# Prompt attention on eight cores: two heads' values stationary in two column tiles, turned probabilities moving

**Trace summary.** The page is one execution under the profiler, slowest core; times in us unless marked ns, Lnnn a source line. Parts: engine busy times, 40 slices in busy tenths (PEclk is TensorE's granted clock), DMA queues, the critical chain, the costliest instruction groups (busy, mean ns, idle before and its releaser), DMA issues. The chain is left out here.

```text
span 845.8 us, 13204 instructions; the slowest of 8 cores (822.4 to 845.8 us)
## 1 busy us (share of the span) xinstructions
PE 730.7 (86%) x4882; PEld 686.9 (81%) x4882; DVE 523.0 (62%) x996; ACT 460.6 (54%) x836; POOL 179.0 (21%) x266
## 2 busy tenths in 40 slices
PE   4489977599839599897879999999799999999995
PEld 4469877598839499895458989999799999999995
DVE  3543786468618599857369783448466666644542
ACT  5513444247719567897735556566565555534430
POOL 1264544245404067562000010000100000000000
PEclk9889999789969599998889999999899999999998
DMA  8847669657682656634627230000184555555521
GB/s 258 256 94 80 82 91 97 87 82 93 103 106 65 191 142 185 178 101 137 164 61 233 45 76 1 26 2 1 41 292 148 180 174 174 180 176 176 172 92 53
DMA packets 45743, 103.52 MB, mean 122 GB/s; under 512 B 10624, under 2 KB 25136, under 8 KB 45040
## 3 DMA queue, kind: packets, MB, share of 16 engines
q1 hardware_dynamic: 42832, 94.90, 46.6%
q0 software_dynamic: 2848, 7.79, 3.3%
HBM read 88.13 MB, written 13.42 MB: 120 GB/s over the span
## 5 line engine op out<-in xcount | busy, mean ns | idle before, releaser
L643 PE MATMUL vacc<-vw_hi,vhi 128*128 128x352 f32 (+1 forms) x272 | 92.0, 338 | 10.4 <-DVE vlo L832 10.4
L643 PE MATMUL vacc<-vw_lo,vhi 128*128 128x352 f32 (+1 forms) x272 | 90.9, 334 | 0.0
L643 PE MATMUL vacc<-vw_hi,vlo 128*128 128x352 f32 (+1 forms) x272 | 90.7, 333 | 0.0
L2058 PE MATMUL facc<-fa_hi,fw_hi 128*128 128x272 f32 x256 | 74.4, 291 | 0.0
L2058 PE MATMUL facc<-fU_hi,fw_hi 128*128 128x272 f32 x256 | 74.2, 290 | 0.0
L2058 PE MATMUL facc<-fa_hi,fw_lo 128*128 128x272 f32 x256 | 74.1, 289 | 0.0
L2058 PE MATMUL facc<-fU_hi,fw_lo 128*128 128x272 f32 x256 | 74.1, 289 | 0.0
L2058 PE MATMUL facc<-fU_lo,fw_hi 128*128 128x272 f32 x256 | 73.7, 288 | 0.0
L2058 PE MATMUL facc<-fa_lo,fw_hi 128*128 128x272 f32 x256 | 73.7, 288 | 0.0
L1164 PE MATMUL kacc<-kx_hi,kw_hi 128*128 128x416 f32 x160 | 60.2, 376 | 14.8 <-DVE kw_lo L1222 11.1
L2174 DVE TENSOR_TENSOR fw_lo<-fw_raw,fw_hi 128x1024 fp32r<-128x1024 f32 x42 | 51.4, 1224 | 34.4 <-ACT fw_hi L2130 34.4
(11 more groups left out here) (292 smaller groups left out, 1993.5 us busy)
## 6 DMA issues: line engine op xcount, KB each, us to landing
fw_raw<-w_blocks SPq DMA_DIRECT2D x42, 512.0 KB, 3.9
S_all<-w_blocks SPq DMA_DIRECT2D x30, 512.0 KB, 4.0
vraw<-x_tiles SPq DMA_DIRECT2D x17, 512.0 KB
DTn<-x_groups SPq DMA_DIRECT2D x40, 208.0 KB, 3.3
values<-vz POOLq DMA_DIRECT2D x16, 352.0 KB, 15.6
keys<-late SPq DMA_DIRECT2D x20, 208.0 KB, 2.0
pV<-values SPq DMA_DIRECT2D x4, 1024.0 KB, 14.2
vraw<-w_queries SPq DMA_DIRECT2D x7, 512.0 KB
```

What stands on the lines that cost most here:

```text
L643: mm = pe.matmul(acc[u % 3][0:rows, 0:HALF_Z], xs[i % 2][:, c, 0:rows], ws[:, c, cols], start=(c == 0 and j == 0), stop=(c == DC - 1 and j ...
L2058: mm = pe.matmul(acc[u % ACC][:, 0:T], w[s % WR][:, c, :], a, start=first and i == 0, stop=last and i == 2)
```

**Timings so far.**

- time of the kernel, median of 3 runs: 861.82 us (854.53 to 893.18)
- profiled execution, slowest core's span: 845.8 us (cores 822.4 to 845.8)
- PE busy: 730.7 us (86%), 4882 instructions
- DVE busy: 523.0 us (62%)
- ACT busy: 460.6 us (54%)
- L1755, products of turned probabilities, PE: 60.3 us, x464, and x160 from the third buffer
- prompt attention within the span: about 435 to 604 us

**Reference program.**

```python
# group A: one value head va (64 wide) for all 8 heads
logits = jnp.einsum('bqhd,bqkd->bqhk', qa, k_sel) * (DH_A ** -0.5) - slopes * dist
p = jax.nn.softmax(where(valid, logits, -inf), axis=-1)
o_a = jnp.einsum('bqhk,bqkd->bqhd', p, v_sel)
# group B: two maps for each head
p = jax.nn.softmax(where(adm, logits, -inf), axis=-1)
o_b = jnp.einsum('bhql,blhe->bqhe', p[:, :, 0] - lam * p[:, :, 1], vb)
...
h = h + concatenate([o_a, subln(o_b)], -1) @ w_o
```

**Patch.** The jobs go in pairs. In group A a pair is two heads: the values of a key block are stationary, 64 columns of the array for each of the two heads (output partitions 0 to 63 and 64 to 127), and the turned probabilities of each head move, 128 columns. The output comes out turned, with the head's values on partitions and the queries as columns, so it is written straight into `OT`, and group A's four output transposes of a tile and their eviction fall away. The inverses of the sums have to be spread over partitions for that: a small matmul with the identity, a copy to SBUF, and a VectorE product instead of a scaling. A pair's turns run two block groups ahead of its products (four turns at the start of a pair), both heads' last short blocks share one bank and one eviction, and there are four buffers of turned probabilities instead of three. Group B's arithmetic stays as it was. ScalarE does the two softmaxes of the next pair after the second and the fourth eviction of the present one.

The diff, cut to its core:

```diff
-    XB, AHEAD = 4, 4
+    PAIRS = JOBS // 2
+    A_PAIRS = H_A // 2
+    XB, NPT = 4, 4
...
+    def is_a(p):
+        return p % PAIRS < A_PAIRS
+    def steps_of(p):
+        G = groups[p // PAIRS]
+        return [(u, k) for k in range(G - 1) for u in range(2)] + [(2, G - 1)] if is_a(p) else [(1, k) for k in range(G)]
...
-        O = S_all[:, STREAM_AT:STREAM_AT + D_MODEL]
-        PTr = [OT[:, 4 * i:4 * i + 4, P:2 * P] for i in range(2)]
-        PTr.append(sb("PTr", [P, 4, P]))
+        O = S_all[:, STREAM_AT:STREAM_AT + H_B * DV_B]
+        PT = [S_all[:, STREAM_AT + H_B * DV_B:STREAM_AT + H_B * DV_B + 4 * P].rearrange("p (j q) -> p j q", j=4),
+              OT[:, 4:8, P:2 * P], sb("PT", [P, 4, P])[:, :, :]]
+        PT_early, PT_late = OT[:, 0:4, P:2 * P], DTn[:, 0:4 * P].rearrange("p (j q) -> p j q", j=4)
+        LATE_FROM = steps_before(PAIRS)
+        RS = [sb(f"RS{i}", [P, P]) for i in range(2)]
...
+            free, use = [], {}
+            def bank(kind, n, sem_value):
+                use[kind, n] = len(free)
+                free.append(sem_value)
+            for p in range(NP):
+                for i in range(len(steps_of(p))):
+                    if is_a(p) and i == len(steps_of(p)) - 1:
+                        bank("r", a_before(p), (s_rc, a_before(p) + 1))
+                    n = steps_before(p) + i
+                    bank("p", n, (s_pt, n + 1))
+                if finishes_after(p) is not None:
+                    bank("f", finishes_after(p), (s_fc, finishes_after(p) + 1))
+            return free, use
...
+            def turn(p, u, k):
+                t = p // PAIRS
+                n = step_index(p, u, k)
+                bank = claim("p", n)
+                for side in range(2) if is_a(p) and k == groups[t] - 1 else (u,):
+                    for j in range(4 * k, min(4 * k + 4, nb[t])):
+                        rows, place = block_rows(t, j), j - 4 * k
+                        if is_a(p) and k == groups[t] - 1:
+                            place = side
+                        tr = pe.transpose(bank[0:rows, place, :], X[(2 * p + side) % XB][:, j * P:j * P + rows], idn[:, :])
+                tr.then_inc(s_tr, 1)
+            def products_a(p, k):
+                t, pv, last = p // PAIRS, PV[p % 2], groups[p // PAIRS] - 1
+                if p % PAIRS == 0 and k == 0:
+                    for part in s_va if t else s_va[0:1]:
+                        pe.wait_ge(part, 16)
+                if k == 0 and p >= 2:
+                    pe.wait_ge(s_out, p - 1)
+                pe.wait_ge(s_pt, step_index(p, 1, k) + 1)
+                for j in range(4 * k, min(4 * k + 4, nb[t])):
+                    rows = block_rows(t, j)
+                    for u in range(2):
+                        n = step_index(p, u, k)
+                        turned = turned_at(n)[0:rows, u if k == last else j - 4 * k, :]
+                        mm = pe.matmul(pv[u * DH:(u + 1) * DH, 0:P], V[0:rows, j, 0:DH], turned,
+                                       start=(j == 0), stop=(j == nb[t] - 1))
+                        if j == min(4 * k + 4, nb[t]) - 1 and (u == 1 or k < last):
+                            mm.then_inc(s_pvg, 1)
...
+            def spread_inverses(p):
+                bank = claim("r", a_before(p))
+                pe.wait_ge(s_ri, p + 1)
+                for u in range(2):
+                    i = (2 * p + u) % 4
+                    mm = pe.matmul(bank[u * DH:(u + 1) * DH, 0, :], ri[:, i:i + 1].to_broadcast([P, DH]), idn[:, :],
+                                   start=True, stop=True)
+                mm.then_inc(s_rm, 1)
+            def apply_a(p):
+                G = groups[p // PAIRS]
+                units = later_units(p)
+                pe.wait_ge(s_ex, 2 * p + 2)
+                for k in range(min(2, G - 1)):
+                    for u in range(2):
+                        turn(p, u, k)
+                for k in range(G):
+                    if k + 2 == G - 1:
+                        spread_inverses(p)
+                        turn(p, 1, k + 2)
+                    elif k + 2 < G - 1:
                         for u in range(2):
+                            turn(p, u, k + 2)
+                    products_a(p, k)
+                    for unit in units[k:k + 1] if k < G - 1 else units[k:]:
+                        logits(*unit)
...
-                def transposes(k):
-                    bank = free_bank()
-                    for j in range(4 * k, min(4 * k + 4, nb[t])):
-                        rows = block_rows(t, j)
-                        tr = pe.transpose(bank[0:rows, j - 4 * k, :], X[g % XB][:, j * P:j * P + rows], idn[:, :])
-                    tr.then_inc(s_tr, 1)
-                def products(k):
-                    n = groups_before(g) + k
-                    if m == 0 and k == 0:
-                        for part in s_va if t else s_va[0:1]:
-                            pe.wait_ge(part, 16)
-                    if m == H_A + 1:
-                        pe.wait_ge(s_v[k], 16)
-                    if k == 0 and done >= 2:
-                        pe.wait_ge(s_out, done - 1)
-                    pe.wait_ge(s_pt, n + 1)
-                    for j in range(4 * k, min(4 * k + 4, nb[t])):
-                        rows = block_rows(t, j)
-                        mm = pe.matmul(pv[:, 0:size], PTr[n % 3][0:rows, j - 4 * k, :], V[0:rows, j, a:a + size],
-                                       start=(j == 0), stop=(j == nb[t] - 1))
-                    mm.then_inc(s_pvg, 1)
...
-                transposes(0)
-                for k in range(1, groups[t]):
-                    transposes(k)
-                    some_logits(k - 1)
-                    products(k - 1)
-                some_logits(slots - 2)
-                products(groups[t] - 1)
-                some_logits(slots - 1)
...
+            def take_inverses(p):
+                n = a_before(p)
+                act.wait_ge(s_rm, n + 1)
+                if p >= 2:
+                    act.wait_ge(s_out, p - 1)
+                act.activation(RS[n % 2][:, :], TP[bank_use["r", n] % 2][:, 0, :], ACT.Copy).then_inc(s_rc, 1)
...
-            for g in range(NG):
-                t, m = divmod(g, JOBS)
-                if m == 1 and t > 0:
-                    finish(t - 1)
-                take(g)
-            finish(TN - 1)
-            act.wait_ge(s_fc, 2 * TN)
+            for p in range(NP):
+                n = len(steps_of(p))
+                if is_a(p):
+                    for i in range(n):
+                        if i == n - 1:
+                            take_inverses(p)
+                        take_turned(p, i)
+                        if i in (1, 3):
+                            softmax(2 * p + 2 + (i > 1))
+                else:
+                    softmax(2 * p + 2)
+                    for i in range(n):
+                        if i == 2:
+                            softmax(2 * p + 3)
+                        take_turned(p, i)
+                if finishes_after(p) is not None:
+                    finish(finishes_after(p))
+            act.wait_ge(s_fc, TN)
...
+            def output_a(p):
+                t, c = divmod(p, PAIRS)
+                dve.wait_ge(s_pvg, steps_before(p + 1))
+                dve.wait_ge(s_rc, a_before(p) + 1)
+                dve.tensor_tensor(OT[:, c, t * P:(t + 1) * P], PV[p % 2][:, 0:P], RS[a_before(p) % 2][:, :], ALU.mult)\
+                    .then_inc(s_out, 1)
...
-            for g in range(NG):
-                t, m = divmod(g, JOBS)
-                first_map = m >= H_A and halves[t] > 1
-                if m % 2 == 0 and first_map:
-                    invert_sums(g)
-                    combine(g)
-                if g + 3 < NG:
-                    take(g + 3)
-                if m % 2 == 0 and not first_map:
-                    invert_sums(g)
-                if g > 0 and applied(g - 1):
-                    finish(g - 1)
-                if FAR_EARLY + g < CLOSE:
-                    choice.close(dve, far, FAR_EARLY + g)
-            finish(NG - 1)
+            for p in range(NP):
+                if is_a(p):
+                    take(2 * p + 3)
+                    invert_sums(p)
+                else:
+                    invert_sums(p)
+                    combine(p)
+                    take(2 * p + 3)
+                finish(p - 1)
+                take(2 * p + 4)
+                if FAR_EARLY + p < CLOSE:
+                    choice.close(dve, far, FAR_EARLY + p)
+            finish(NP - 1)
```

More of the change, by code:

```diff
@@ L1566, in attend_prompt, with steps_before, step_index, a_before @@
     groups = [-(-b // 4) for b in nb]
-    NG = TN * JOBS
+    NG, NP = TN * JOBS, TN * PAIRS
     SLOPE = SLOPE_A + [s for s in SLOPE_B for _ in range(2)]
-    def applied(g):
-        return g % JOBS < H_A or g % 2 == 1
+    W = H_A * DH
+    def is_a(p):
[3 more added lines that the diff above has]
```

(186 more changed lines are left out.)

87 lines of the change are left out of this document (31 added, 56 removed).

**Predicted.** TensorE was taken to bound the prompt attention; with tiles side by side -22 + 19 + 4 - 4 = about -3 us, likeliest 863 us, range 846 to 886 us; faster by over 2% 0.14, within 2% 0.56, slower 0.30.

**After the run.** The edit cost 2.5% of the run time.

The changed kernel takes 879.61 us (median of 4 runs, 874.01 to 893.45) against 877.5 us for the kernel before in the same set, whose own runs lie between 854.53 and 901.0 us. Those medians hold disturbed runs; the ratio is formed without them: 1.0253 times the time before, 95% interval 1.018 to 1.0326. The change made the kernel slower; the interval lies wholly above 1, but its lower end does not reach 2%. The prediction expected next to no change: 3 us less by its sum, 863 us as the likeliest time. The median fell inside its range of 846 to 886 us, but the loss was not foreseen.

What follows compares the result with a forecast made beforehand.

Steps and rivals of the forecast that it cites:

- what was to pay for the waits: Group A's products in the prompt attention: 416 records side by side give back 22 us; some 4 us of gaps fall away.
- That TensorE bounds the prompt attention: Prompt attention: TensorE sets the pace, busy 20.00 of 20.00 us from 520 to 540, while ScalarE works 10.79 us.
- That the two tiles run side by side and save 22 us: Group A's 416 products fall to about 0.055 us each, giving back 22 us; held somewhat likelier than tiles in series.
- That four turns in a row meet a softmax of 2.0 us, for 19 us: Group A pair starts: fifth turn awaits the third eviction behind a softmax; 2.8 us per late pair, 1.9 us per early.
- Some 4 us of today's gaps fall away: Prompt attention: some 4 us of the gaps present before the change disappear, entered as -4 in the sum.
- 3 to 5 us for entering and leaving the tiles: Group A: entering and leaving column tiles about 70 times exposes pipeline latency, estimated 3 to 5 us, entered as +4.
- The named way to the other side, tiles in series: Group A's products: the two tiles do not overlap, nothing pays for the waits; about +20 us, kernel 884 us.

**Why the prediction missed.**

The main cause of the measured 2.5% is the order in which the pairs make TensorE wait, not the new arithmetic. With the turns put back to one block group ahead and the closing steps of the choice put back to two a pair, everything else as changed, the kernel took 0.9964 times the time before (0.9897 to 1.0031), and the prompt attention 169.2 us against 193.3 in the changed kernel and 173.3 before.

Two steps of the prediction failed. It had no term for VectorE's loop, whose new order cost 7 us. And what was to pay for the waits was far too large: without them its sum is -22 + 4 - 4 = -22 us, but with the two orders put back the attention was only 4 us shorter than before. Step by step:

- **That TensorE bounds the prompt attention** held. Before the change it was busy 20.00 of 20.00 us in a stretch of the late tile; every wait put into it showed in the time.
- **That the two tiles run side by side and save 22 us** held nearly. The two heads' records start 0.01 us apart and the next two 0.11 us on. The spacing of the products in both group A stages, summed over the starts of core 2, fell from 41.1 to 22.6 us, so 19 us, and to 21.0 us in the kernel with both orders put back. With one head's products issued after the other's, the kernel took 905.57 us beside 866.25 us before. The Trainium skill, "TensorEngine Tiling (Array Packing)", Key Properties, says that different tiles can load and multiply in parallel; this trace agrees.
- **That four turns in a row meet a softmax of 2.0 us, for 19 us** was the right mechanism and near in size. Its own times (done at 2.4 us, the bank free at 4.7 us) give 2.3 us for a late pair and not the 2.8 us that went into the sum. TensorE stood still 1.82 us in each late pair, 1.0 us in three of the four early ones and 3.06 us in the other, where it waited for the inverses behind a scan of 4.45 us on VectorE, besides short waits of 0.25 us. Turns one group ahead took 9.4 us off the late stage and 6.7 us off the early one, 16 us with the clock's share and the wait for the inverses. Moving the softmaxes alone took 7.3 us off the late stage but 0.7 us off the early one. The Trainium skill, "TensorEngine Tiling (Array Packing)", PSUM Bottleneck, warns that tiling speeds up TensorE but not the emptying of PSUM, which may become the limit. The trace agrees in part: evictions stayed at 0.60 us each, but ScalarE was busy only 37.85 of 70.10 us in the late stage, so it was the place of the evictions and not their sum that held TensorE.
- **VectorE's loop was taken to be harmless; it has no term.** This step failed. The closing steps of the key choice went from one a job to one a pair. A step of 2.3 to 2.4 us then stood ahead of each of the first three combines of group B, and TensorE waited 3.26, 0.68 and 1.91 us; with the low clock behind the first wait, group B's early stage went from 27.3 to 32.8 us though its arithmetic is unchanged. With the steps as dense as before it was 27.1 us, and the attention 6.8 us shorter. The wait of 3.06 us for the inverses stayed in that kernel and fell to 0.3 us with the turns one group ahead, so it is counted there.
- **"Some 4 us of today's gaps fall away"** was wrong; here the second failed step has its largest part. Before, the two group A stages held only 2.7 us of idle time, and even in the best order they hold 6.0 us: the logits' waits for VectorE stayed (2.5 us in both kernels on core 2), and short waits for evictions came new, 2.2 us.
- **3 to 5 us for entering and leaving the tiles** was too small, the next part of that step. The first product starts 0.20 us behind the last turn where one with 128 stationary columns starts 0.11 us behind it, and the logits 0.20 us behind the last product instead of 0.03 us. Over 24 ways in, 24 ways out and 8 times the inverses that is an estimate of 7.7 us.
- **The clock was left out.** Before, it was 1.00 from the first turn to the end of the attention (core 2). In the changed kernel the four stages had 0.94, 0.92, 0.98 and 0.96, which is (0.06 x 43.8 + 0.08 x 32.8 + 0.02 x 70.1 + 0.04 x 38.6) / 0.5 = 16 us at the level of 1.2 GHz, up to 8 us of lost time. In the first three it followed the waits: with both orders put back it was 1.00 there. The fourth kept 0.96 and took no longer than before.

The sum, mended with these: -3 us as forecast; +2 us, as the products save 20 us in the best order and not 22; +4 us for switching (8 instead of 4); +7 us for the gaps (3 more instead of 4 fewer); some +5 us that lie in turns and logits, whose starts moved apart, and in the inverses, and that no run splits; and +5 us for the two orders, which cost 24 us together instead of 19. That is the measured +20 us.

That the measured median lies in the range of 846 to 886 us is owed to the width of the range, not to the sum. The named way to the other side, tiles in series, was not what happened. That its figure of 884 us is what 861.82 us times 1.0253 gives is chance.

**What to carry to other kernels.**

When a loop goes from jobs to pairs, write out each engine's order again, also of work that has nothing to do with the change: what was done once an iteration is now spread over twice the time and can land ahead of something that the bounding engine needs. Where transposes have to be evicted by another engine before the next ones can start, keep products or logits between bursts of transposes, and no long step ahead of an eviction that has no cover: the first of these alone gave 14.7 us here. A gain on a full engine shows only once its waits are gone, and idle time there can cost twice: behind a wait of 3.26 us the next eight transposes took 1.97 us instead of 1.04 us. Price what the new form adds around the matmuls too: here the products saved 20 us and what surrounds them took 16 us back even in the best order.

**What the hardware showed.**

- Two f32 matmuls of 64 stationary and 128 moving columns in the two column tiles start 0.01 us apart, and the next two 0.11 us later: twice the rate of one tile, whose records started 0.11 us apart.
- Going in and out of the column tiles showed in the starts: 0.20 us from the last transpose to the first product against 0.11 us with 128 stationary columns, and 0.20 us from the last product to the logits against 0.03 us.
- They overlap even when one head's eight records are issued ahead of the other's eight: the second head's first records started between the first head's last four, 0.055 us apart, and a group took 1.51 us instead of the 1.71 us with 128 stationary columns.
- Eight f32 products with 64 moving columns took 1.00 us and with 128 moving columns 1.05 us when 128 columns were stationary, and 64 stationary with 128 moving start no closer (0.11 us). A narrower load by itself brought nothing.
- The granted clock fell with the waits: behind a wait of 3.26 us it was 0.50 and eight turns took 1.97 us instead of 1.04 us, and the three stages with new waits had 0.92 to 0.98 where the kernel before had 1.00.
